# A hybrid attention and Mamba-2 block on 8 cores: earlier bank releases, group maxima a slot later, halo and dt bias first, the branch result reloaded in pieces, four output blocks on half the output weights

## The chip, the cores and the metric

One Trainium2 chip, 8 cores. Cores 2b and 2b+1 share batch element b: the even core computes its first 1024 tokens, the odd one its last 1024. Every core runs the same program on 2048 token rows, of which the last 1024 are its own; on the even core the first 1024 are zeros that stand for "no history". Nothing passes between cores. The metric is the device time of the slowest core, in microseconds (us), as a median of runs. Engines: PE (TensorE, matrix products), DVE (VectorE), ACT (ScalarE), POOL (GpSimd, which here also issues the weight DMAs) and SP (SyncE, which issues the other DMAs). PSUM, where PE writes, has 8 banks of 512 f32 columns; the code calls them bank(0) to bank(7).

## The reference, cut to what matters

```python
xn = rms_norm(h, norm_w)
q, k, v, z_attn, z_ssd, xbc, dt_raw, gate_logits = split(xn @ w_in)     # 2048 -> 24640 columns
q, k = partial_rope(q, positions), partial_rope(k, positions)           # first 32 of 128 dims of a head
# 3 head groups of 8 heads, (window, dilation) = (128,1), (512,4), (2048,16); per group out o_g and log-sum-exp l_g
attn = sum_g softmax_g(l_g) * o_g                                       # groups merged by their denominators
y_attn = (attn * silu(z_attn)) @ w_attn_br
xs, B, C = split(silu(depthwise_conv4(xbc)))                            # 4 taps back: a halo of 3 tokens
dt = softplus(dt_raw + dt_bias)                                         # then the chunked SSD scan, 8 groups of 8 heads
y = (ssd(xs, B, C, dt) + xs * d_skip) * silu(z_ssd)
y_ssd = rms_norm(y, ssd_norm_w) @ w_ssd_br                              # 4096 -> 2048
gates = sigmoid(gate_logits + gate_b)
h = h + (gates[0] * y_attn + gates[1] * y_ssd) @ w_out
return rms_norm(h, final_norm_w)
```

## The kernel before

Each engine has its own program, written out in order, and semaphores join them. `ev.sig(..., event)` marks an instruction's end as an event, `ev.at(event)` is waited for. Engines run strictly in order: what stands behind a waiting instruction waits too. Two lists give the order of the work on all engines: `ATT` (first step, attention, the first 8 gates, dt) and `PLAN` (the SSD part and the last 24 gates).

**First step** (`first_step`). The 16 blocks of 128 rows of x are loaded by SP into a ring of four. For block n, `xq` is the square on ACT (L1008) with the mean on DVE (L1287), `xr` the root on ACT (L1013) and the reciprocal and scaling on DVE (L1292, L1294, into a ring of three, `xsb`), `xt` 16 transposes on PE (L709) into banks 4, 5 or 6, 7, and `xe` the copy to `xnT` on ACT (L1018). Between them stand products that need only part of xnT: `za` units (L746, silu on ACT L1056), q and k units of the first attention step (L721), each followed by its `rope`.

**Attention** runs in slots. A slot is one projection unit of about 7 us on PE (q or k L721, v L735) into banks 0, 1 or 2, 3 in turn, then small steps of the softmax of the step before, on another index i each: `s1` (scores on PE L778, mask, maximum and its negative on DVE L1337 to L1352, exp on ACT L1074), `s2` one slot on (P transposed on PE L789, copied by ACT L1084), `s3` two slots on (P times V on PE L803, copied by ACT L1096, bank 6), and for the last group g = 0 `s4` (the groups' results merged on DVE L1385 to L1398) and `s5` (transposed on PE L813). With g = 0, `s2` also takes the maxima over the groups on DVE (L1359 to L1366), for which the statistics of the other groups come back by DMA (`mst<-Std`), and then their exp on ACT (L1087); `s3` the merge weights (L1371 to L1378). The rope of a q or k unit comes last in its slot on DVE: three products from PSUM (L1311 to L1313, event `turned`) and the sum into Qp or Kp (L1321, event `roped`); ACT copies the other half of the heads (L1040, event `qk copy`). There are four head blocks hb, each with g = 2, 1, 0.

**Banks.** On PE, `free[bank]` names the event that frees a bank, and `wait_bank` waits for it before the next product into it. A q or k unit's banks are freed by `roped`.

**SSD** (`PLAN`). For each of 8 groups: convolution inputs (L680, copied by ACT L1137, L1140, taps on DVE L1456), z units (L849), a gate unit, while the scan of the group before runs in between (`f1`, `f2`, `f3`). The c tile (i == 5) also makes 3 halo columns (L831) into bank 5, which ACT copies (L1129); `f1` then writes bank 5 (L901). Ahead of all this DVE adds the dt bias out of banks 0 and 2 (L1407). During the last 16 gates SP reloads the branch result from DRAM (`YGT`) into xnT and `YTb`.

**Branch products and output.** sa, sb and ab tiles, gates, merged into mT; then the output product (L970) in 8 blocks `tb` of 128 tokens by 4 pieces `n` of 512 columns, on 8 tiles of w_out, four early and four at the end; residual on DVE (L1553), norm, store.

## Time and profile before

| | |
|---|---|
| Time, median of 3 runs | 2710.81 us (2708.62 to 2843.16) |
| The profiled execution | 2718.61 us, its slowest core's span 2717.5 us |
| Spans of the 8 cores in it | 2687.7 to 2717.5 us |
| PE busy | 2487.7 us (92%) |
| DVE, ACT, POOL busy | 1596.8, 1288.3, 331.3 us |
| Mean granted TensorE clock, core 3 | 0.970 |

The rows below are of core 3, the slowest. In a row of the chain in time, or of a group, the figure in brackets is the engine's idle time just before, with the instruction that ended it. "PEclk" is the granted clock as a share of full speed.

### The profile page before, as it was taken

What the parts mean: (1) busy time and instruction counts of PE and PEld (TensorE: products, weight loads), DVE (VectorE), ACT (ScalarE), POOL (GpSimd) and SP (SyncE); (2) the same over time, 40 slices, a digit from 0 to 9 for tenths busy, and PEclk for the clock granted to TensorE, in tenths of its full rate; (3) what the DMA queues carried; (4) which work ended last, traced back from release to release, by engine and by line L of the source; (5) the groups of instructions that cost most, each with busy time, mean ns of one, the idle gap of its engine ahead of it and who ended that gap; (6) DMA issues with size and microseconds to landing.
All of it is one profiled execution on the core that took longest, in us unless ns stands there. A gap on an engine that the chain in (4) does not pass through costs nothing.

```text
span 2717.5 us, 45995 instructions; the slowest of 8 cores (2687.7 to 2717.5 us)
## 1 busy us (share of the span) xinstructions
PE 2487.7 (92%) x16234; PEld 1460.5 (54%) x16234; DVE 1596.8 (59%) x2196; ACT 1288.3 (47%) x2539; POOL 331.3 (12%) x317
## 2 busy tenths in 40 slices
PE   4899889979988997999999999999999979999988
PEld 3576556655664664464646464646464634444433
DVE  4546576666558644448787878787878734111123
ACT  5624324433433455447676767676767635000012
POOL 0000000000000001001111111111111112233300
PEclk8999999989999998999999999999999989999989
DMA  9523423423423357334444444444444499577663
GB/s 244 127 39 70 73 55 64 71 58 65 79 55 74 63 71 113 71 47 90 78 87 81 86 81 86 78 90 77 91 76 91 71 207 137 132 138 139 120 164 135
DMA packets 207143, 256.41 MB, mean 94 GB/s; under 512 B 120644, under 2 KB 164932, under 8 KB 192456
## 3 DMA queue, kind: packets, MB, share of 16 engines
q0 software_dynamic: 131472, 130.30, 33.5%
q1 hardware_dynamic: 74728, 122.25, 14.5%
q8 instruction: 136, 2.23, 0.3%
q10 hardware_dynamic: 720, 0.92, 0.2%
q14 instruction: 87, 0.71, 0.1%
HBM read 348.33 MB, written 35.39 MB: 141 GB/s over the span
## 4 chain that ended last, share of the span: by engine, by line
PE 61%; DVE 15%; issue 8%; ACT 7%; DMA 7%; SPq 1%; DVEq 1%; POOL 1%; ACTq 0%; POOLq 0%
PE ps L680 27%; PE ps L735 9%; PE ps L721 8%; PE ps L849 6%; DVE arena L1456 4%; PE ps L970 4%; PE ps L746 2%; ACT arena L1192 2%; DMA xnT<-w_o 2%; DMA Std<-arena 1%; DVE arena L1321 1%; DVE arena L1313 1%; DVE arena L1312 1%; DVE arena L1311 1%; ACT L1192 1%
## 5 line engine op out<-in xcount | busy, mean ns | idle before, releaser
L680 PE MATMUL ps<-xnT,wbf 128*128 128x512 bf16 x4352 | 977.7, 384 | 34.5 <-DMA wbf<-wt 14.5
L680 PEld LDWEIGHTS ps<-xnT,wbf 128*128 128x128 bf16 x4352 | 423.9, 99 | 544.4 <-issue 67.0
L721 PE MATMUL ps<-xnT,wbf 128*128 128x512 bf16 (+1 forms) x2048 | 443.4, 376 | 25.1 <-DVE arena L1321 24.7
L1456 DVE SCALAR_TENSOR_TENSOR arena<-arena,cst_s 128x1024 f32<-128x1024 f32 x264 | 345.2, 1307 | 44.8 <-ACT arena L1140 25.8
L721 PEld LDWEIGHTS ps<-xnT,wbf 128*128 128x128 bf16 x2048 | 194.3, 99 | 251.1 <-issue 42.5
L735 PE MATMUL ps<-wbf,xnT 128*128 128x256 bf16 x2368 | 274.3, 278 | 21.0 <-DVE arena L1321 20.9
L735 PEld LDWEIGHTS ps<-wbf,xnT 128*128 128x128 bf16 x2368 | 254.9, 124 | 34.9 <-issue 22.7
L1580 POOL DMA_DIRECT2D wbf<-wt x145 | 111.8, 771 | 1255.4 <-PE ps L721 522.1
L849 PE MATMUL ps<-wbf,xnT 128*128 128x256 bf16 x2048 | 228.8, 273 | 0.0
L1337 DVE TENSOR_TENSOR arena<-ps,arena 128x512 f32<-128x512 f32 (+1 forms) x96 | 66.0, 687 | 254.5 <-PE ps L778 254.4
L849 PEld LDWEIGHTS ps<-wbf,xnT 128*128 128x128 bf16 x2048 | 199.1, 98 | 23.4
L1242 ACT ACTIVATE arena<-arena 128x512 f32<-128x512 f32 x32 | 20.2, 630 | 358.6 <-DVE arena L1553 358.1
L1074 ACT ACTIVATE arena<-arena 64x128 bf16<-64x128 f32 (+1 forms) x256 | 113.8, 445 | 141.0 <-DVE arena L1352 140.9
L1040 ACT ACTIVATE arena<-ps 64x1024 bf16<-64x1024 f32 (+2 forms) x74 | 63.2, 867 | 222.9 <-PE ps L721 222.4
L680 PE MATMUL ps<-arena,wbf 128*128 128x512 bf16 x768 | 167.1, 379 | 0.0
L1192 ACT ACTIVATE arena<-arena 128x128 f32<-128x128 f32 x512 | 156.5, 388 | 0.7
L1483 DVE TENSOR_TENSOR arena<-arena 128x1024 bf16<-128x1024 f32 x64 | 78.4, 1225 | 121.5 <-ACT arena L1192 112.6
L1587 POOL CAST arena<-arena 128x512 bf16<-128x512 f32 x64 | 75.1, 1173 | 522.4 <-DVE arena L1517 522.4
L1538 DVE TENSOR_TENSOR arena<-ps,arena 128x1024 f32<-128x1024 f32 x16 | 19.6, 1225 | 190.3 <-PE ps L680 190.3
L680 PEld LDWEIGHTS ps<-arena,wbf 128*128 128x128 bf16 x768 | 75.1, 98 | 90.9 <-issue 0.6
L970 PE MATMUL ps<-xnT,arena 128*128 128x512 bf16 x512 | 113.4, 385 | 11.2 <-DMA xnT<-w_o 11.2
L1137 ACT ACTIVATE arena<-ps 128x1024 f32<-128x1024 f32 x88 | 89.4, 1016 | 68.0 <-PE ps L680 68.0
(168 smaller groups left out, 2980.5 us busy)
## 6 DMA issues: line engine op xcount, KB each, us to landing
wbf<-wt POOLq DMA_DIRECT2D x88, 1024.0 KB, 9.0
arena<-CSd SPq DMA_DIRECT2D x64, 512.0 KB, 3.9
wbf<-wt POOLq DMA_DIRECT2D x56, 512.0 KB, 7.4
arena<-x SPq DMA_DIRECT2D x24, 1024.0 KB, 8.6
Od<-arena SPq DMA_DIRECT2D x64, 128.0 KB, 2.5
arena<-Od SPq DMA_DIRECT2D x32, 256.0 KB, 3.3
Gd<-arena SPq DMA_DIRECT2D x32, 256.0 KB, 3.9
arena<-Gd SPq DMA_DIRECT2D x32, 256.0 KB, 8.6
```

Of the source, the lines that this page charges most:

```text
L680: ins = PE.matmul(out=bank(b0 + tt), lhsT=wb[:, kc, ct * 128:(ct + 1) * 128], rhs=rhs(koff + kc, tt), start=(first and kc == 0), stop=(las ...
L721: ins = PE.matmul(out=bank(b0 + j + n)[:, 0:t1 - t0], lhsT=wb[:, kc, ct * 128:(ct + 1) * 128], rhs=m.xnT[:, kc, t0:t1], start=(kc == 0), s ...
L735: ins = PE.matmul(out=oap, lhsT=m.xnT[:, kc, t0:t0 + d * 127 + 1:d], rhs=wb[:, kc, 0:256], start=(kc == 0), stop=(kc == KC - 1))
L849: ins = PE.matmul(out=bank(b0 + ci // 2)[:, (ci % 2) * 256:(ci % 2 + 1) * 256], lhsT=m.xnT[:, kc, t0:t0 + 128], rhs=wb[:, kc, 0:256], star ...
L970: ins = PE.matmul(out=bank(4 * (tb % 2) + n), lhsT=m.mT[:, kc, tb * 128:(tb + 1) * 128], rhs=wo_cols(m, kc, n * 512, 512), start=(kc == 0) ...
L1074: ins = A.activation(out=m.P[i % 2][0:nq, ln * nk:(ln + 1) * nk], in_=m.Sm[i % 2][0:nq, ln * nk:(ln + 1) * nk], func=AF.Exp, scale=SCALE, ...
L1137: A.activation(out=xr[:, 3:1027], in_=bank(b0, 2), func=AF.Copy).then_inc(*ev.sig("xbc_copied", "xr", g, i, h))
L1192: ins = A.activation(out=csb[:, j, :], in_=csb[:, j, :], func=AF.Exp, bias=m.nbias[:, c, g * 8 + j:g * 8 + j + 1])
L1456: V.scalar_tensor_tensor(out=m.cacc[k % 2], in0=m.xraw[h][:, t:t + 1024], scalar=cst[:, C_CW + cti * 4 + t:C_CW + cti * 4 + t + 1], in1=m. ...
L1483: V.tensor_tensor(out=m.MT[q % 2], in0=m.csb[q % 2], in1=m.CBm[q % 2].unsqueeze(1).to_broadcast([128, 8, 128]), op=ALU.mult).then_inc(*ev. ...
L1580: P.dma_start(out=m.W3[i % 3][:, 0:WT[i][3], 0:WCOLS[i]], in_=wt_src(m, i)).then_inc(*ev.sig("tile_landed%d" % (i % 3), "wbf", i, by=16))
L1587: P.tensor_copy(out=m.st_bf[q % 2], in_=m.st[g % 2]).then_inc(*ev.sig("state_cast", "st_bf", g, c))
```

## The change

It has seven parts.

1. **Square to its own buffer, first step reordered.** ACT's square writes `xjunk`, so that it waits for no transposes; DVE's scaling waits for them instead. za units stand earlier, transposes of a block stand a unit behind its scaling, and the first half of the low k blocks stands one unit earlier.
2. **Banks of q and k.** The first bank is freed by `turned` (the products), the second by `qk copy`; DVE no longer waits for `qk copy` ahead of its sum.
3. **Group maxima a slot on.** Maxima and gap exp move from `s2` to `s3`, the weights from `s3` to `s4`.
4. **Halo first, dt bias first.** PE makes the halo ahead of the c tile's own product; DVE adds the dt bias ahead of its wait for the last attention store.
5. **YGT reload by groups.** Seven DMAs of four tiles each behind gates 17 to 23, in place of two of eight and one of twelve behind gate 16.
6. **Output product.** Blocks 0 to 3 make their first two pieces on the first half of w_out, then their last two; banks by `o_bank`.
7. **xres in four buffers**: three loads and fnw are issued at once, the fourth when the branches are merged.

```diff
-        self.xres = [carve(79872 + i * 8192, [128, D], F32) for i in range(2)]
+        self.xres = [carve(o, [128, D], F32) for o in (79872, 88064, 0, 57344)]
...
+O_PIECES = [(_t, _k) for _h in range(2) for _t in range(4) for _k in (2 * _h, 2 * _h + 1)] + [(_t, _k) for _t in range(4, 8) for _k in range(4)]
+def o_bank(tb, n):
+    return (0, 4, 2, 6)[tb] + n % 2 if tb < 4 else 4 * (tb % 2) + n
...
-            if p == 16:
-                SP.wait_ge(*ev.at("halo mm", 7))
-                SP.wait_ge(*ev.at("YGT", 6, 7))
-                for q2 in range(2):
-                    SP.dma_start(out=m.xnT[:, q2 * 8:(q2 + 1) * 8, 0:NO], in_=m.YGT[q2 * 1024:(q2 + 1) * 1024, :].rearrange("(k p) t -> p k t", p=128),
...
-                SP.dma_start(out=m.YTb, in_=m.YGT[2048:3584, :].rearrange("(k p) t -> p k t", p=128)).then_inc(*ev.sig("ytb_landed", "YTb", by=16))
+            if p in (17, 18, 19, 20):
+                q4 = p - 17
+                if q4 == 0:
+                    SP.wait_ge(*ev.at("halo mm", 7))
+                    SP.wait_ge(*ev.at("YGT", 6, 7))
+                SP.dma_start(out=m.xnT[:, q4 * 4:(q4 + 1) * 4, 0:NO], in_=m.YGT[q4 * 512:(q4 + 1) * 512, :].rearrange("(k p) t -> p k t", p=128),
...
+            elif p in (21, 22, 23):
...
-            free[b0] = free[b0 + 1] = ("roped",) + it[1:]
+            free[b0], free[b0 + 1] = ("turned",) + it[1:], ("qk copy",) + it[1:]
...
             if i == 5:
                 wait_bank(5)
                 for kc in range(KC):
                     ins = PE.matmul(out=bank(5)[:, 256:259], ...)
                 ins.then_inc(*ev.sig("halo_done", "halo mm", g))
                 free[5] = ("halo copied", g)
+            b0 = 2 * SLOT[it]
+            wait_bank(b0, b0 + 1)
+            proj(it, wb, 16, ct, ..., b0, (0, 1))
...
-            if n >= 3:
-                A.wait_ge(*ev.at("xT", n - 3))
-            A.activation(out=m.xsb[n % 3], in_=m.xin[n % 4], func=AF.Square, accum_out=m.stat[:, n:n + 1])
+            if n:
+                A.wait_ge(*ev.at("x squared", n - 1))
+            A.activation(out=m.xjunk, in_=m.xin[n % 4], func=AF.Square, accum_out=m.stat[:, n:n + 1])
...
-            if g == 0:
-                A.wait_ge(*ev.at("max gaps", hb, i))      # at the end of s2; now at the end of s3, behind "o out"
...
-        elif kind == "s2" and it[2] == 0:
+        elif kind == "s3" and it[2] == 0:
...
-        elif kind == "s3" and it[2] == 0:
+        elif kind == "s4":
...
+    for c8 in range(2):
+        V.wait_ge(*ev.at("proj", "dt", c8))
+        V.tensor_tensor(out=m.dx[...], in0=bank(2 * SLOT["dt", c8])..., in1=cst[:, C_DTB:C_DTB + 64]..., op=ALU.add)
     V.wait_ge(*ev.at("ATd", 3))
...
-            P.wait_ge(*ev.at("xin", 2 * i + 3))
+            P.wait_ge(*ev.at("xin", 3 * i - 1))
```

Three places show what the order of instructions becomes. The lines of the changed kernel have other numbers: L709 is L735 there, L746 is L772, L721 is L747.

The first is PE in the first step, between the first four blocks' transposes and the last q or k unit of it. Transposes are x16 for a block, `wbf,xnT` x64 is a za unit, `xnT,wbf` x32 a q or k unit. Before:

```order
L709 MATMUL ps<-cbf,arena 128x128 x64
L746 MATMUL ps<-wbf,xnT 128x256 x64
L709 MATMUL ps<-cbf,arena 128x128 x64
L746 MATMUL ps<-wbf,xnT 128x256 x128
L709 MATMUL ps<-cbf,arena 128x128 x16
L746 MATMUL ps<-wbf,xnT 128x256 x64
```

and in the changed kernel:

```order
L735 MATMUL ps<-cbf,arena 128x128 x64
L772 MATMUL ps<-wbf,xnT 128x256 x64
L735 MATMUL ps<-cbf,arena 128x128 x16
L772 MATMUL ps<-wbf,xnT 128x256 x64
L735 MATMUL ps<-cbf,arena 128x128 x48
L772 MATMUL ps<-wbf,xnT 128x256 x128
```

The second za unit moved ahead of the transposes of blocks 5, 6 and 7, and the last two stand together behind them.

The second is DVE where the statistics of the other groups come back (`stats_landed`), in the slots of i = 1 and 2 of (hb 0, g 0). L1337 to L1352 before are L1362 to L1377 now (scores and maximum), L1311 to L1321 are L1337 to L1346 (rope). Before:

```order
L1337 TENSOR_TENSOR arena<-ps,arena 128x512 [waits scored,exp_done]
L1345 TENSOR_REDUCE arena<-arena 128x2 [waits score_out]
L1352 TENSOR_SCALAR arena<-arena 128x2 [waits score_max]
L1359 TENSOR_TENSOR arena<-arena 128x16 [waits stats_landed]
L1361 TENSOR_TENSOR arena<-arena 128x2 [waits max_of_two]
L1365 TENSOR_TENSOR arena<-arena 128x2 [waits max_of_three]
L1366 TENSOR_TENSOR arena<-arena 128x4
L1311 TENSOR_TENSOR arena<-ps,arena 64x1024 [waits projected,roped]
L1312 TENSOR_TENSOR arena<-ps,arena 32x1024
L1313 TENSOR_TENSOR arena<-ps,arena 32x1024
L1321 TENSOR_TENSOR arena<-arena 64x1024 [waits rope_products,qk_copied]
```

and in the changed kernel:

```order
L1337 TENSOR_TENSOR arena<-ps,arena 64x1024 [waits projected,roped]
L1338 TENSOR_TENSOR arena<-ps,arena 32x1024
L1339 TENSOR_TENSOR arena<-ps,arena 32x1024
L1346 TENSOR_TENSOR arena<-arena 64x1024 [waits rope_products]
L1362 TENSOR_TENSOR arena<-ps,arena 128x512 [waits scored,exp_done]
L1370 TENSOR_REDUCE arena<-arena 128x2 [waits score_out]
L1377 TENSOR_SCALAR arena<-arena 128x2 [waits score_max]
L1384 TENSOR_TENSOR arena<-arena 128x16 [waits stats_landed]
L1386 TENSOR_TENSOR arena<-arena 128x2 [waits max_of_two]
L1390 TENSOR_TENSOR arena<-arena 128x2 [waits max_of_three]
L1391 TENSOR_TENSOR arena<-arena 128x4
```

The wait for the statistics moved behind one rope and one more s1.

The third is SP behind gates 16 to 21 (`Gd<-arena` stores a gate, `arena<-CSd` loads scan decays). Before:

```order
L616 DMA Gd<-arena 128x1024 [waits gate_done]
L622 DMA xnT<-YGT 128x8x1024 [waits halo_done,y_stored]
L622 DMA xnT<-YGT 128x8x1024
L629 DMA arena<-YGT 128x12x1024 [waits conv_tap,silu_done,to_token_major,history_state]
L589 DMA arena<-CSd 128x1024 [waits m_done]
L616 DMA Gd<-arena 128x1024 [waits gate_done] x2
```

and in the changed kernel:

```order
L630 DMA Gd<-arena 128x1024 [waits gate_done]
L637 DMA xnT<-YGT 128x4x1024 [waits halo_done,y_stored]
L630 DMA Gd<-arena 128x1024 [waits gate_done]
L637 DMA xnT<-YGT 128x4x1024
L603 DMA arena<-CSd 128x1024 [waits m_done]
L630 DMA Gd<-arena 128x1024 [waits gate_done]
```

One piece of the reload now stands between two gate stores.

## Rows read from the trace of the kernel before

**Rows 1.** The page, part 1: busy us, share of the span, instructions.

```profile
PE 2487.7 (92%) x16234; PEld 1460.5 (54%) x16234; DVE 1596.8 (59%) x2196; ACT 1288.3 (47%) x2539; POOL 331.3 (12%) x317
```

**Rows 2.** PE's waits, whole span: total us, times, longest.

```profile
PE ps L721 <- DVE arena L1321: 24.7, 9, 4.0
PE ps L735 <- DVE arena L1321: 20.9, 7, 4.8
...
PE ps L803 <- ACT arena L1096: 15.0, 4, 6.2
```

**Rows 3.** Timeline, first step (start us, us, engine line, count [idle before <- releaser]).

```profile
48.68 1.90 ACT L1008 ACTIVATE arena<-arena 128x2048 bf16<-128x2048 f32 x1
...
55.78 1.87 PE L709 MATMUL ps<-cbf,arena 128*128 128x128 bf16 x16 [7.24 <-DVE arena L1294]
...
67.58 16.34 PE L746 MATMUL ps<-wbf,xnT 128*128 128x256 bf16 x128 [2.44 <-ACT xnT L1018]
...
155.56 28.14 PE L735 MATMUL ps<-wbf,xnT 128*128 128x256 bf16 x256
```

**Rows 4.** Stretches: us, PE busy (instructions), PEclk, DMA share, GB/s.

```profile
46.00:156.00 110.00, 83.56 (x584) 0.88 0.54 125
```

**Rows 5.** Timeline where the group statistics land, hb 0.

```profile
328.66 0.17 DVE L1359 TENSOR_TENSOR arena<-arena 128x16 f32<-128x16 f32 x1 [10.77 <-DMA arena<-Std]
...
330.20 0.58 PE L803 MATMUL ps<-arena 128*128 128x128 bf16 x4 [6.25 <-ACT arena L1096]
...
335.46 8.57 PE L735 MATMUL ps<-wbf,xnT 128*128 128x256 bf16 x64 [4.68 <-DVE arena L1321]
```

**Rows 6.** The same place for hb 1: the unit behind it.

```profile
556.21 9.12 PE L735 MATMUL ps<-wbf,xnT 128*128 128x256 bf16 x64 [4.58 <-DVE arena L1321]
```

**Rows 7.** Timeline of PE in four successive rope slots, hb 0.

```profile
379.60 8.60 PE L721 MATMUL ps<-xnT,wbf 128*128 128x512 bf16 x32 [3.99 <-DVE arena L1321]
...
410.26 0.61 PE L778 MATMUL ps<-arena 128*64 128x128 bf16 x4 [2.56 <-DVE arena L1321]
```

**Rows 8.** DVE in the same slots, 367 to 411 us: timeline, then its largest group of waits.

```profile
408.03 1.87 DVE L1321 TENSOR_TENSOR arena<-arena 64x1024 bf16<-64x1024 f32 x1 [0.17 <-DVE arena L1313]
...
DVE arena L1337 <- PE ps L778: 1.9, 1, 1.9
```

**Rows 9.** Timeline from the last attention step into the SSD part.

```profile
1077.84 0.06 DVE L1401 MEMSET arena<- 128x3 f32 x1 [9.90 <-DMA ATd<-arena]
...
1080.38 16.68 PE L680 MATMUL ps<-xnT,wbf 128*128 128x512 bf16 x64 [11.91 <-DVE arena L1407]
...
1086.76 1.23 DVE L1417 TENSOR_TENSOR arena<-arena,stat 128x1024 f32<-128x1024 f32 x1 [0.17 <-DVE arena L1414]
...
1096.89 1.88 PE L858 MATMUL ps<-arena,cst_s 128*128 128x512 f32 x4
```

**Rows 10.** Timeline around the halo copy, group 1 of the scan.

```profile
1371.49 0.17 ACT L1129 ACTIVATE arena<-ps 128x3 f32<-128x3 f32 x1 [4.24 <-DVE arena L1456]
```

**Rows 11.** Timeline behind gate 16.

```profile
2175.88 7.15 SPq L629 DMA_DIRECT2D arena<-YGT  x1
...
2201.47 9.02 PE L680 MATMUL ps<-xnT,wbf 128*128 128x512 bf16 x32 [14.03 <-DMA wbf<-wt]
...
2215.79 8.69 PE L680 MATMUL ps<-xnT,wbf 128*128 128x512 bf16 x32 [4.86 <-ACT arena L1219]
```

**Rows 12.** Weight tile issued at 2176.10: issue to landing.

```profile
DMA to landing us min/median/max: 25.0/25.0/25.0
```

**Rows 13.** Stretches, all engines' busy time, PEclk, DMA share, GB/s.

```profile
2185.00:2210.00 25.00, 10.97 (x50) 4.61 (x49) 3.76 (x5) 0.00 (x0) 2.19 (x2) 0.73 1.10 258
2240.00:2260.00 20.00, 20.00 (x113) 9.51 (x112) 11.72 (x15) 13.69 (x28) 5.71 (x6) 1.00 1.04 143
```

**Rows 14.** Output product, 2564 to 2718 us: timeline.

```profile
2584.74 13.98 PE L970 MATMUL ps<-xnT,arena 128*128 128x512 bf16 x64
...
2609.89 99.39 PE L970 MATMUL ps<-xnT,arena 128*128 128x512 bf16 x448 [11.18 <-DMA xnT<-w_o]
```

More of the change, by code:

```diff
@@ L315, in first_step @@
             out.append(("rope",) + u[1:])
-    for p in prev:
-        out += x("e", p)
+    assert not prev
+    for n in there:
+        out += x("e", n)
+    klo = klo[1:]
     for u in klo + v:
@@ L649, in store, with load @@
                      ).then_inc(*ev.sig("out_stored%d" % (tb % 2), "out", tb, n, by=16))
-    for tb in range(8):
-        if tb >= 2:
-            SP.wait_ge(*ev.at("o scaled", tb - 2, 1))
-        SP.dma_start(out=m.xres[tb % 2], in_=m.x[(T - NO) + tb * 128:(T - NO) + (tb + 1) * 128, :],
-                     ).then_inc(*ev.sig("x_landed%d" % (tb % 2), "xres", tb, by=16))
-        if tb == 0:
-            SP.dma_start(out=m.fnw_b, in_=m.fnw_d[:, :]).then_inc(*ev.sig("fnw_landed", "fnw", by=16))
-        else:
-            store(tb - 1, 0)
-            store(tb - 1, 1)
+    def load(tb):
+        if tb >= 4:
+            SP.wait_ge(*ev.at("o scaled", tb - 4, 1))
+        elif tb == 3:
+            SP.wait_ge(*ev.at("merged", 15))
+        SP.dma_start(out=m.xres[tb % 4], in_=m.x[(T - NO) + tb * 128:(T - NO) + (tb + 1) * 128, :],
+                     ).then_inc(*ev.sig("x_landed%d" % (tb % 4), "xres", tb, by=16))
+    load(0)
+    load(1)
+    load(2)
+    SP.dma_start(out=m.fnw_b, in_=m.fnw_d[:, :]).then_inc(*ev.sig("fnw_landed", "fnw", by=16))
+    load(3)
+    for tb in range(7):
+        store(tb, 0)
+        store(tb, 1)
+        if tb < 4:
+            load(tb + 4)
     store(7, 0)
@@ L965, in pe_program, with o_proj @@
             free[b0] = free[b0 + 1] = ("u1", dp * 2 + ct)
-    def o_proj(tb, ns, k0, k1):
-        for n in ns:
-            for kc in range(k0, k1):
-                ins = PE.matmul(out=bank(4 * (tb % 2) + n), lhsT=m.mT[:, kc, tb * 128:(tb + 1) * 128], rhs=wo_cols(m, kc, n * 512, 512),
-                                start=(kc == 0), stop=(kc == KC - 1))
-            if k1 == KC:
-                ins.then_inc(*ev.sig("projected", "proj", "o", tb, n))
-                free[4 * (tb % 2) + n] = ("res", tb, n)
+    def o_proj(tb, n, k0, k1):
+        b = o_bank(tb, n)
+        if k0 == 0:
+            wait_bank(b)
+        for kc in range(k0, k1):
+            ins = PE.matmul(out=bank(b), lhsT=m.mT[:, kc, tb * 128:(tb + 1) * 128], rhs=wo_cols(m, kc, n * 512, 512), start=(kc == 0), stop=(kc == KC - 1))
+        if k1 == KC:
+            ins.then_inc(*ev.sig("projected", "proj", "o", tb, n))
+            free[b] = ("res", tb, n)
     PE.wait_ge(*ev.at("merged", 13))
@@ L1096, in act_program @@
             A.activation(out=m.Ob[i % 2][0:nq, 0:w], in_=bank(6)[0:nq, 0:w], func=AF.Copy).then_inc(*ev.sig("o_out", "o out", hb, g, i))
+            if g == 0:
+                A.wait_ge(*ev.at("max gaps", hb, i))
+                A.activation(out=m.ex[i % 2], in_=m.ex[i % 2], func=AF.Exp, scale=SCALE).then_inc(*ev.sig("gaps_exp", "gap exp", hb, i))
         elif kind == "s5":
@@ L1404, in dve_program @@
     V.tensor_scalar(out=m.Aneg, in0=m.Aneg, scalar1=-1.0, scalar2=None, op0=ALU.mult).then_inc(*ev.sig("a_neg", "Aneg"))
-    for c8 in range(2):
-        V.wait_ge(*ev.at("proj", "dt", c8))
-        V.tensor_tensor(out=m.dx[:, c8 * 8:(c8 + 1) * 8, :], in0=bank(2 * SLOT["dt", c8]).rearrange("p (c h) -> p c h", c=8),
-                        in1=cst[:, C_DTB:C_DTB + 64].unsqueeze(1).to_broadcast([128, 8, 64]), op=ALU.add).then_inc(*ev.sig("dt_biased", "dt biased", c8))
     V.wait_ge(*ev.at("dt biased", 1))
@@ L1546, in dve_program @@
     V.wait_ge(*ev.at("merged", 15))
[L1547 to L1549 removed]
+    for tb, n in O_PIECES:
+        xr = m.xres[tb % 4]
+        ss4, ss2 = m.stat[:, 40 + 4 * (tb % 4):44 + 4 * (tb % 4)], m.stat[:, 56 + tb % 4:57 + tb % 4]
         V.wait_ge(*ev.at("xres", tb))
[L1551 to L1553 removed]
+        V.wait_ge(*ev.at("proj", "o", tb, n))
+        V.tensor_tensor(out=xr[:, n * 512:(n + 1) * 512], in0=bank(o_bank(tb, n)), in1=xr[:, n * 512:(n + 1) * 512], op=ALU.add).then_inc(*ev.sig("residual_added", "res", tb, n))
+        if n < 3:
+            continue
         V.wait_ge(*ev.at("o squared", tb, 3))
@@ L1598, in pool_program @@
                 w_dma(free + 3)
-            free = used.get(("halo mm", it[1]) if it[0] == "conv" and it[2] == 5 else ("proj",) + it)
+            free = used.get(("proj",) + it)
         if it[0] == "f1":
```

120 lines of the change are left out of this document (58 added, 62 removed).

## The prediction

> **What bounds the kernel now.** I read first the page's busy times: PE is busy 2487.7 of 2717.5 us, the next engine 1596.8 [rows 1]. So at most 230 us are idle on the bound engine, and a gain can only be a wait of PE that goes, with the slow products behind it; what another engine saves counts only there. PE's own waits say which ones this change touches [rows 2]: DVE's rope sum L1321 ends 24.7 + 20.9 us of them, the copy of P times V L1096 15.0. The rest I took place by place from the timeline. Behind a longer wait the granted clock is at its lower level, 1.2 GHz: the unit after the 4.68 us wait took 8.57 us [rows 5], four units without a wait 28.14 us, or 7.04 each [rows 3]. So a wait costs itself and some 1.5 us more. I count on core 3.
>
> **The change part by part.**
>
> *First step.* From 46 to 156 us PE is busy 83.6 of 110 us, at clock 0.88 [rows 4]. Two chains matter. ACT cannot square block 5 before 48.68, since the silu of the first za unit stands ahead of it, and from there to the copy of block 7 it takes until 67.58 [rows 3]. Neither is moved. What is moved is the work of PE: the second za unit now runs inside that stretch, where PE waited 7.24 us once and 2.44 once. From 67.6 on PE has left 8 units of 7.04 and 8 blocks of transposes, 1.87 us each at the lower clock, so 0.94: 56.3 + 7.5 = 63.8, which ends at 131.4. In this part transposes stand a unit behind their scaling, and I followed ACT and DVE through it by their durations and found both near full but ahead; I add 4 us for what they are late, and the v units begin at 135.4 in place of 155.56 [rows 3]. **Gain 20**, bounds 8 (ACT late at every pair) and 24 (no wait left). Taking x blocks and the second weight tile at once costs DMA time only ahead of 46 us, where block 5 has over 8 us to spare.
>
> *Group maxima.* DVE stood 10.77 us before the statistics landed; ACT's gap exp waited behind it, ACT's copy L1096 behind that, PE 6.25 us, and then, since the rope was late too, 4.68 us more, with 1.5 us of lower clock [rows 5]: 12.4 us in hb 0. In the change DVE does a rope (5.8 us) and one more s1 ahead of the wait, and PE's unit behind it is a v unit, whose banks that rope has already freed. DVE then waits some 3 us for the same landing, ahead of anything PE needs. hb 1 shows the same, 4.58 us and 9.12 against 7.04 [rows 6]; hb 3 has gates there in place of ropes. Over all the L1096 waits sum to 15.0 [rows 2], the second wait comes three times (4.68, 4.58 and about 4.6), the lower clock too (1.5, 2.1 and about 2): 15.0 + 13.9 + 5.6 = **35**, bounds 28 (DVE's 3 us reach PE) and 37.
>
> *Banks of q and k.* The release moves ahead of the sum L1321, 1.87 us plus 0.17 [rows 8]. It looks worth 2 us for each of 13 waits (9 + 7 of [rows 2], less the three of the maxima). But in the slots where it is waited for, DVE is full: from 367 to 411 us it waits for PE only 1.9 us, all at the start, and its sum ends at 409.9 [rows 8]. PE would start its unit at 377.5 and not 379.60, and then wait that much longer at the scores of the next step (410.26), which still need `roped` [rows 7]. Moreover the later weights (some 1.4 us) now stand in the slot of that s1, ahead of the rope that frees the next v unit's bank. I take **0**, bounds -3 and +10 over the three head blocks.
>
> *dt bias first.* DVE held the bank until the last attention store landed at 1077.8; PE waited 11.91 us and its two units took 16.68 in place of 14.1 [rows 9]. Now the bank is free as soon as the last merge is done, near 1068.6, and the two units end by 1084. But the next product needs `da`, and that chain begins with the same landing: DVE's L1417 ended at 1088.0 and moves ahead only by the two bias adds, 1.3 us, to 1086.7. PE's sums start there in place of 1096.89 [rows 9]: 10.2, less 0.8 for the halo columns, which now wait for an exp of bank 5. **Gain 9.4**, bounds 7 and 12. What is late next: `da`, some 3 us.
>
> *Halo first.* ACT's halo copy at 1371.49 had waited 4.24 us for the taps of the tile before (L1456 on DVE), not for PE's columns, and f1 on PE waits for the copy [rows 10]. The columns come 7 us earlier and the copy does not. **0**, bounds -1 and +7.
>
> *YGT reload.* 7 MB went out at once behind gate 16; SP sat 7.15 us in the issue of the last piece, the weight tile issued at 2176.10 landed after 25.0 us, and PE waited 14.03 and 4.86 us, with 3.6 us of lower clock: 22.5 us [rows 11, 12]. Now each gate slot of 7.4 us carries 1 MB of it beside a gate tile (0.5), a gate store and half a scan load (0.5): 2 MB in 7.4 us is 270 GB/s, against 258 moved in the crowded stretch and 143 in the quiet one [rows 13]. So the stretch is just over what was seen: 2 MB at 258 takes 7.8 us, 0.4 us a slot for 7 slots, and each tile is held up by one piece. I leave 5.5 us of waits. **Gain 17**, bounds 3 (all 7 slots bound by DMA at the DMA share of 1.04 to 1.10, where the reload's own time cannot be hidden) and 21.
> The Trainium skill ("DMA: Bandwidth & Descriptors", Queues, rings and completion order) says that each DMA engine goes round the queues that have work, a packet at a time. By that a tile is slowed only while a piece of the reload is in flight, so pieces should help by more the shorter they are; the sum would stay near 17, and a 25.0 us landing under a full queue agrees with it.
>
> *Output product.* Its first 64 products end at 2598.7 and it waited 11.18 us for w_o, then 3.4 us of lower clock [rows 14]. Now 128 products (28.0 us at 13.98 for 64) need only the first half, until 2612.7. But SP issues two more MB of x in that stretch, at about 258 GB/s [rows 13] 8 us of DMA, so that w_o lands near 2617 and not 2609.9. PE waits 4.5 us in place of 11.18 and the lower clock stays in part: the last 384 products (84 us) end at 2702.5 in place of 2709.3. **Gain 6**, bounds 1 (w_o later by 13) and 14.
>
> **Sum.** 20 + 35 + 0 + 9.4 + 0 + 17 + 6 = 87. The profiled execution took 2718.61, so 2631; it stands 7.8 us above the median of the runs before, so I predict 2624 for a median. All seven bounds at once would be 43 and 125.
>
> **The rivals.**
>
> *A. DMA and ACT take back the ends.* If the reload keeps the gates DMA-bound (gain 3), the last half of w_o comes later (1), and the first step is bound by ACT (8 to 12), it leaves 35 + 9.4 + 3 + 1 + 10 = 58: 2653. For it: DMA share at 1.04 already in the quiet stretch [rows 13]. Against it: 115 GB/s more were moved at nearly the same share, so the share isn't the limit.
>
> *B. The bank release pays in full.* If DVE catches up in the rope slots, 13 waits of 2 us and their lower clock go: 26 + 10 more, 2588. For it: 45.6 us stand at L1321 [rows 2]. Against it: DVE's own row, full from 367 on [rows 8].
>
> *C. Slower.* Every piece of the reload sits in SP's queue ahead of the next gate's store; that store frees the only gate buffer, and ACT's copy behind it frees PE's banks. If each of the 7 pieces held its gate as the 3 MB piece did (25.0 us for a tile in place of some 8, so 17), that is 119 - 22.5 = 96 us against a gain of 70 elsewhere: 2737. It decides from 13 us a piece on. Against it: at the 258 GB/s of that stretch a piece is in flight for 4 us [rows 13].
>
> *D. Part of the change does nothing.* That holds for the halo and the bank release in my own sum; if the statistics wait moved to PE as well, 35 would shrink to some 10: 2649.
>
> **How the numbers follow.** Mine 0.60, with a range of its own from 2606 to 2645. A 0.19, B 0.08, C 0.02, D 0.08, smaller mixes of these 0.03. The range from 2598 to 2655 takes in A and D and the upper half of B. A measurement of this kernel tells about 2% from no change, which is 2656.6: mine, B and most of A and D lie below it, so faster 0.87, same 0.11, slower 0.02.
>
> **What would show it.** v units of the first step begin near 135 us. No L803 wait on L1096 above 1 us in the first three g = 0 steps, and DVE waits there for the statistics for some 3 us. L721 waits on DVE (the products then) persist in the rope slots, with the one at the scores longer than 2.56. PE's f32 sums start near 10 us nearer to the ATd landing. L901 still waits some 2 us in each scan group. Gate tiles land in 8 to 14 us, with PE waits under 8 us in all. One w_o wait of 3 to 7 us. It would be wrong if DVE's 3 us reached PE, if ACT's gap exp held up a q or k copy, now a bank's release of its own, or if the gates ran at over 8.5 us a slot.

## The result, and the profile after

The changed kernel took 0.9754 of the time of before (95% interval 0.9726 to 0.9782): 2644.5 us against 2711.2. Its median over four runs reads 2741.62 us only because one die was held at a lower clock in two of them; the comparisons here leave such runs out. Predicted were 2624 us, 2598 to 2655. The side and the range held; the gain was 67 us from run to run and 73.9 us from profile to profile (2718.61 to 2644.67), where the sum said 87. Some luck is in it: 2644.5 lies at the edge of the forecast's own narrower range (2606 to 2645) and nearer to the rivals A (2653) and D (2649), of which neither holds as a whole, and two of the errors below cancel.

The page of the changed kernel, part 1, to be held against [rows 1], for its slowest core, again core 3:

```profile
PE 2470.3 (93%) x16234; PEld 1453.6 (55%) x16234; DVE 1599.0 (60%) x2196; ACT 1287.9 (49%) x2539; POOL 331.3 (13%) x317
```

PE is 17.4 us less busy for the same 16234 products, which is lower clock that went, and 56.5 us less idle. Its waits (total us, times, longest), against [rows 2]:

```profile
PE ps L747 <- DVE arena L1339: 19.8, 9, 3.3
...
PE ps L706 <- DMA wbf<-wt: 16.5, 4, 6.1
PE ps L804 <- DVE arena L1346: 16.4, 6, 5.2
...
PE ps L829 <- ACT arena L1115: 0.8, 2, 0.4
```

L803's 15.0 us of before became L829's 0.8, as forecast, while DVE waits 4.0 to 4.2 us for the statistics in each of the first three head blocks. The rope's 24.7 + 20.9 us, with 5.5 more at the scores, became 19.8 at the banks and 16.4 at the scores. The weight tiles of the gates cost 16.5 us, 14.5 in before; I had left 5.5.

One core at a time misleads here, because the cores differ in when a DMA lands. So I took six marks in the timelines of all eight cores of each profile and averaged them: the first v unit, the scores of index i = 4 of the last attention step, the first product of f1, the sum of squares spread ahead of the first sb tile (L949 before, L975 after), the first output product, and the end. Each column is the us from one mark to the next.

| kernel | first step | attention | dt, prep | scan, gates | branches | output | end |
|---|---|---|---|---|---|---|---|
| before | 154.6 | 850.9 | 192.8 | 1109.8 | 264.1 | 129.4 | 2701.7 |
| changed | 138.9 | 821.9 | 182.2 | 1106.6 | 264.2 | 119.6 | 2633.4 |
| changed, again | 139.9 | 820.5 | 182.0 | 1106.0 | 264.2 | 120.8 | 2633.4 |
| gain | 15.7 | 29.0 | 10.6 | 3.2 | 0 | 9.8 | 68.3 |
| predicted | 20 | 35 | 9.4 | 17 | 0 | 6 | 87 |

The kernel before has one profile here, of 2718.6 us, while its median on the chips used below lies between 2698 and 2721; on one of them it was 56 us above the changed kernel and not 67. So the row of gains, attention above all, can be off by several us on its side of before.

The largest miss stands in one column: 3 us where 17 were promised. The timeline of PE in the gates (start, us, line, [idle before <- releaser]), to be held against [rows 11]:

```profile
2135.85 7.07 PE L706 MATMUL ps<-xnT,wbf 128*128 128x512 bf16 x32 [3.57 <-DMA wbf<-wt]
...
2148.89 9.92 PE L706 MATMUL ps<-xnT,wbf 128*128 128x512 bf16 x32 [5.47 <-DMA wbf<-wt]
...
2175.35 7.07 PE L706 MATMUL ps<-xnT,wbf 128*128 128x512 bf16 x32 [1.35 <-DMA wbf<-wt]
...
2188.98 8.66 PE L706 MATMUL ps<-xnT,wbf 128*128 128x512 bf16 x32 [6.06 <-DMA wbf<-wt]
```

Two waits of 14.03 and 4.86 us turned into four of 1.4 to 6.1, and the lower clock behind the two longest remains: 9.92 and 8.66 us for a unit of 7.07. Why, the DMA view of that stretch says (2120 to 2190 us; queue: packets, MB, share of 16 engines' time; then issues, KB each, median us to landing):

```profile
q1 hardware_dynamic: 5301, 11.31, 59.2%
q0 software_dynamic: 14568, 3.70, 57.5%
...
wbf<-wt POOLq DMA_DIRECT2D x8, 512.0 KB, 16.0
```

q0 carries the weight tiles, q1 all that SP issues. A MB of weight tiles took 0.575 x 70 / 3.70 = 10.9 us of all 16 engines, a MB of the rest 0.592 x 70 / 11.31 = 3.7 us. The tiles travel in packets of 254 bytes, 44 ns each; the others' packets have 2.1 KB and take 125 ns. So a MB of tiles has 3 times the price. How much of that is the packets' size, the same queue of the kernel before shows over 500 to 900 us, where the tiles have 256 columns and not 128 (packets, MB, share):

```profile
q0 software_dynamic: 2304, 16.78, 25.1%
```

There the packets have 7.3 KB and a MB takes 0.251 x 400 / 16.78 = 6.0 us. Size accounts for 10.9 against 6.0. What is left, 6.0 against 3.7, is not parted by any run: POOL's queue, or the cast from f32 in DRAM to bf16 on the way. The Trainium skill ("DMA: Bandwidth & Descriptors", Specifications) puts the least transfer for line rate at 512 B. By that rule packets of 254 bytes are dear per byte, and the trace agrees, for that part of the price.

### The profile page after: what moved, and what is told of

Its sections match the earlier page's. It is cut to its first block, busy times and chain, and to the rows that moved or that the text cites. A ratio compares the mean times of both kernels' runs of the same rounds, so it can differ in the third digit from the quotient of the medians.

```text
span 2643.6 us, 45982 instructions; the slowest of 8 cores (2621.0 to 2643.6 us)
## 1 busy us (share of the span) xinstructions
PE 2470.3 (93%) x16234; PEld 1453.6 (55%) x16234; DVE 1599.0 (60%) x2196; ACT 1287.9 (49%) x2539; POOL 331.3 (13%) x317
## 4 chain that ended last, share of the span: by engine, by line
PE 60%; DVE 15%; ACT 8%; issue 8%; DMA 7%; DVEq 1%; POOL 1%; SPq 0%; ACTq 0%; POOLq 0%
PE ps L706 23%; PE ps L747 11%; PE ps L761 9%; PE ps L875 7%; DVE arena L1479 4%; PE ps L998 3%; ACT arena L1216 2%; DMA xnT<-w_o 2%; PE ps L772 2%; DMA Gd<-arena 2%; DMA wbf<-wt 1%; ACT L1216 1%; DVE arena L1453 1%; PE ps L908 1%; DVE arena L1346 1%
## 5 line engine op out<-in xcount | busy, mean ns | idle before, releaser
L706 PE MATMUL ps<-xnT,wbf 128*128 128x512 bf16 x4352 | 969.2, 382 | 20.1 <-DMA wbf<-wt 16.5
L747 PE MATMUL ps<-xnT,wbf 128*128 128x512 bf16 (+1 forms) x2048 | 446.5, 378 | 19.8 <-DVE arena L1339 19.8
L747 PEld LDWEIGHTS ps<-xnT,wbf 128*128 128x128 bf16 x2048 | 195.1, 100 | 247.6 <-issue 40.6
L761 PE MATMUL ps<-wbf,xnT 128*128 128x256 bf16 x2368 | 265.0, 273 | 0.5 <-ACT arena L1062 0.4
L875 PE MATMUL ps<-wbf,xnT 128*128 128x256 bf16 x2048 | 228.8, 273 | 0.0
L1362 DVE TENSOR_TENSOR arena<-ps,arena 128x512 f32<-128x512 f32 (+1 forms) x96 | 66.0, 687 | 231.6 <-PE ps L804 231.2
```

The costliest lines, as they stand in the source:

```text
L706: ins = PE.matmul(out=bank(b0 + tt), lhsT=wb[:, kc, ct * 128:(ct + 1) * 128], rhs=rhs(koff + kc, tt), start=(first and kc == 0), stop=(las ...
L747: ins = PE.matmul(out=bank(b0 + j + n)[:, 0:t1 - t0], lhsT=wb[:, kc, ct * 128:(ct + 1) * 128], rhs=m.xnT[:, kc, t0:t1], start=(kc == 0), s ...
L761: ins = PE.matmul(out=oap, lhsT=m.xnT[:, kc, t0:t0 + d * 127 + 1:d], rhs=wb[:, kc, 0:256], start=(kc == 0), stop=(kc == KC - 1))
L875: ins = PE.matmul(out=bank(b0 + ci // 2)[:, (ci % 2) * 256:(ci % 2 + 1) * 256], lhsT=m.xnT[:, kc, t0:t0 + 128], rhs=wb[:, kc, 0:256], star ...
```

## The experiments

Each kernel is the changed kernel with one part undone or moved. Where a stage is given it is the mean over eight cores, as in the table, and is compared with the mean of the changed kernel's two profiles. The changed kernel itself was run again, as a mark on the chip of three of the others (maxima, banks, first step); the rest ran on chips where only the kernel before stood beside them.

> The changed kernel as it is, as the mark for the other kernels of this chip. Ratio to before 0.975 as measured first (0.9726 to 0.9782), about 2652 us where before takes 2720; in its trace the same waits at the gates, 14 to 20 us on weight tiles.

Measured: 2642.1 us, where before took 2698 on that chip, ratio 0.979 from these; its stages are in the table and repeat to 1.4 us. On core 1, its slowest, the gates wait 17.0 us on weight tiles.

### The reload of the branch result

**As before**: one edit, the three DMAs behind gate 16 again.

```diff
-            if p in (17, 18, 19, 20):
+            if p == 16:
+                for q2 in range(2):
+                    SP.dma_start(out=m.xnT[:, q2 * 8:(q2 + 1) * 8, 0:NO], in_=m.YGT[...])
+                SP.dma_start(out=m.YTb, in_=m.YGT[2048:3584, :]...)
```

> The changed kernel with one part undone: the branch result is reloaded again in three DMAs behind gate 16. Theory P, the prediction: pieces are worth 17 us, since each piece holds up only its own weight tile; this kernel takes 2661 us and its gates wait over 30 us on weight tiles. Theory Q, read off the trace of the changed kernel: over 2120 to 2190 us the weight tiles took 57.5% of all 16 DMA engines' time for 3.70 MB and the other queue 59.2% for 11.31 MB, so a gate slot with a piece asks for about 11 us of DMA in a slot of 7.4 us, and what is asked in all does not change by cutting it: this kernel takes 2647 us (2644 to 2650), its gates losing some 2 us more than the 20 or so that the changed kernel loses.

Measured: 2648.2, 2649.5, 2651.7 and 2683.3 us, ratio to before 0.9772 (0.9714 to 0.983), in which the last run weighs; it alone is not explained. Scan and gates take 1111.9 us against 1106.3: 5.6 us. The single wait on a tile is back, 14.07 us on core 2, its slowest. So the pieces are worth some 6 us and not 17; theory Q (2644 to 2650) is near, theory P (2661) falls. This is one profile, and the scan stage of kernels with the pieces spreads from 1103.5 to 1108.0, so the 6 can be 4 to 8.

**In 14 pieces** of 0.5 MB behind gates 17 to 30.

```diff
-            if p in (17, 18, 19, 20):
+            if 17 <= p <= 24:
+                SP.dma_start(out=m.xnT[:, q2 * 2:(q2 + 1) * 2, 0:NO], ...)   # q2 = p - 17
+            elif 25 <= p <= 30:
+                SP.dma_start(out=m.YTb[:, q2 * 2:(q2 + 1) * 2, :], ...)      # q2 = p - 25
```

> The changed kernel with the reload in 14 pieces of 0.5 MB behind gates 17 to 30. Theory Q (total DMA time bounds the gates): only what is free in the later slots can be used; there the DMA share was 0.82 to 1.12, so 6 to 9 us of the 26 us of reload are hidden: 2637 us (2633 to 2641). Theory P (a tile is late only by the piece in flight with it): a piece of 2 us of DMA holds its tile by less than the tile is ahead, no gate waits: 2625 us. A third, R: tiles are late because POOL issues them late, behind its casts that wait for DVE (L1633 <- DVE 8 to 10 us in the slots of the waits): pieces matter little, 2643 us.

Measured: ratio 0.9707 (0.9688 to 0.9726), 2638.0 to 2644.0 us, scan and gates 1098.9 us: 7.4 us less than the changed kernel, in Q's 6 to 9. Four waits on tiles are left on core 6, its slowest, none above 1.46 us; on the other cores they reach 3.0. These pieces are shorter and also spread over 14 gates in place of 7, and no run parts the two.

**None**: the floor. The branch product reads other resident data for these 28 of its 32 tiles, so only the time says something.

```diff
-    PE.wait_ge(*ev.at("YT"))
-            PE.wait_ge(*ev.at("YTb"))
-    buf, j = (m.xnT, kc) if kc < 16 else (m.YTb, kc - 16) if kc < 28 else (m.YT7, kc - 28)
+    buf, j = (m.xnT, kc) if kc < 16 else (m.YT7, kc % 4) if kc < 28 else (m.YT7, kc - 28)
```

> The changed kernel without any reload of the branch result: the branch product reads other resident data for those parts, so only the time is of use. It is the floor of what the reload costs. Theory Q: no gate waits on a weight tile for more than 1 us, 2623 us (2620 to 2627), which puts the price of the reload in the changed kernel at 20 to 22 us. Theory R: waits of 10 us or more stay in the gates, 2635 us or more.

Measured: 2623.3 and 2624.5 us, scan and gates 1087.7 us, no wait on a weight tile in the gates: the reload cost the changed kernel 18.6 us. Its DMA view over the same 70 us:

```profile
q0 software_dynamic: 18692, 4.75, 72.1%
q1 hardware_dynamic: 2127, 5.11, 25.5%
...
wbf<-wt POOLq DMA_DIRECT2D x10, 512.0 KB, 7.8
```

With no reload at all the gates keep the DMA engines at 98%, 72% for the tiles alone, and a tile lands in 7.8 us. Theory R, that POOL issues the tiles late, falls: the same issues behind the same casts were in time.

**Early**: the first 4 MB ahead of the gates, behind the last product that reads the first half of xnT; the last 3 MB in six pieces behind every second gate.

```diff
+        if it[0] in ("z", "conv") and it[1] == 7 and PLAN.index(it) > PLAN.index(("conv", 7, 3, 0)):
+            q4 = XT_AFTER.index(it)
+            if q4 == 0:
+                SP.wait_ge(*ev.at("proj", "conv", 7, 3, 0))
+            SP.dma_start(out=m.xnT[:, q4 * 4:(q4 + 1) * 4, 0:NO], in_=m.YGT[q4 * 512:(q4 + 1) * 512, :]...)
...
-            elif p in (21, 22, 23):
+            if p in (17, 19, 21, 23, 25, 27):
+                SP.dma_start(out=m.YTb[:, q2 * 2:(q2 + 1) * 2, :], ...)      # q2 = (p - 17) // 2
```

> The changed kernel with the first 4 MB of the reload moved ahead of the gates, one piece of 1 MB behind each of the four units that follow the last product of the first half of xnT (there the DMA share is 0.38 to 0.47), and the last 3 MB in six pieces of 0.5 MB behind every second gate from 17 to 27. Theory Q: 15 us of DMA time go to a stretch that has over 25 us free, and the gates keep 11 us over 11 slots: PE waits on weight tiles for under 4 us in place of 16.5, and with the lower clock gone 2628 us (2624 to 2633). Theory R (late issue on POOL): the waits at the gates stay above 10 us, 2640 us or more.

Measured: ratio 0.9653 (0.9636 to 0.9671), its interval wholly below that of the changed kernel, though that one was measured on other chips; in us it is 2624.1 to 2628.6, against 2648.2 or more for the old reload on the same chip. Scan and gates take 1089.2 us, 1.5 above the floor. No core waits more than once in the gates for a tile, at most 3.4 us. On core 3 that wait is where the early pieces are:

```profile
2103.04 7.07 PE L705 MATMUL ps<-xnT,wbf 128*128 128x512 bf16 x32 [2.06 <-DMA wbf<-wt]
```

and two stretches show where the DMA went (us, PE, PEld, DVE, ACT, POOL busy, PEclk, DMA share, GB/s):

```profile
2068.00:2110.00 42.00, 39.85 (x335) 29.09 (x334) 27.74 (x33) 24.90 (x49) 9.13 (x8) 1.00 0.85 174
2120.00:2190.00 70.00, 70.00 (x376) 33.06 (x375) 37.16 (x48) 42.02 (x89) 19.55 (x20) 1.00 1.11 183
```

The stretch ahead of the gates, at 0.38 in the changed kernel (2050 to 2110 us), takes the 4 MB at 0.85; in the gates PE is busy 70.00 of 70 us. A share of 1.11 still goes without a wait, 1.17 was the share of the changed kernel, with 16.5 us of them. Neither is a fixed limit: with 14 pieces, core 2 shows 1.27 from 2145 to 2215 us.

### Attention: maxima and banks

**Maxima back in s2.** On DVE the maxima and the merge weights stand a slot earlier, on ACT the gap exp is at the end of s2 again.

```diff
-        elif kind == "s3" and it[2] == 0:
+        elif kind == "s2" and it[2] == 0:
...
-        elif kind == "s4":
+        elif kind == "s3" and it[2] == 0:
```

> The changed kernel with the group maxima back in s2 (with gap exp, and the weights in s3). Theory P, the prediction: 35 us go (28 to 37), ratio to the changed kernel 1.013; the three waits of 4.5 to 6.3 us on ACT's copy of P times V, and the longer ones of 4.6 us at the v unit behind, are there again. Rival M: since q and k banks are now free at the products, DVE has caught up part of the lateness by then, and the second wait (4.6 us, and its lower clock) does not come back: 20 us, ratio 1.008.

Measured: 2656.9 us (2647.4 to 2658.6) against 2642.1 on the same chip: 15 us, ratio 1.006, below theory P's 35 and rival M's 20. Attention takes 831.4 us against 821.2: 10.2. Core 1, its slowest, has the waits (DVE, then PE):

```profile
312.45 0.17 DVE L1384 TENSOR_TENSOR arena<-arena 128x16 f32<-128x16 f32 x1 [11.37 <-DMA arena<-Std]
```

```profile
314.00 0.59 PE L829 MATMUL ps<-arena 128*128 128x128 bf16 x4 [6.96 <-ACT arena L1118]
317.13 9.68 PE L761 MATMUL ps<-wbf,xnT 128*128 128x256 bf16 x64 [2.55 <-DVE arena L1339]
```

The first wait is all there, three times, 15.8 us in all. The second, 4.68 us in [rows 5], is 2.55: the v unit now follows the rope's products and not its sum. Why the mean isn't 35 the cores say, one by one. The table has DVE's waits for the statistics in the first three head blocks, and attention in this kernel; the changed kernel's takes 819.9 to 824.2 us on every core of its two profiles.

| cores | DVE's waits, us | attention, us |
|---|---|---|
| 1 | 11.4, 9.4, 8.3 | 848.7 |
| 0, 2, 5, 7 | longest 9.3 to 11.1, no core long in all three | 833.5 to 835.9 |
| 3, 4, 6 | none above 4.7 | 819.8 to 822.6 |

So three long waits cost 27 us, one or two some 14, short ones nothing: only where the wait is long does it reach PE. Before is like this too: 10.77 us on its core 3 [rows 5], but 4.30 on core 7 and 4.97 on core 0.

**Banks free at the rope's sum again.**

```diff
-            free[b0], free[b0 + 1] = ("turned",) + it[1:], ("qk copy",) + it[1:]
+            free[b0] = free[b0 + 1] = ("roped",) + it[1:]
...
+            V.wait_ge(*ev.at("qk copy", *key))
```

> The changed kernel with the banks of q and k free at the rope's sum again. Theory P: DVE is full in the rope slots, so 0 us (-3 to +10), ratio 1.000 to the changed kernel; the wait at the score products, 5.2 us in the changed kernel, goes back to some 2.5 us and the two waits for banks ahead of it grow by 2 us each. Rival B: 13 waits grow by 2 us each and nothing else shrinks: 26 to 36 us, ratio 1.010 to 1.014.

Measured: 2655.0 us (2654.2 to 2655.6) against 2642.1 on the same chip: 13 us, ratio 1.005. Attention takes 833.1, so 11.9, much the same on every core (831.5 to 835.0), and 2.4 go in the first step. My 0 falls; rival B has the sign and half the size. PE in the rope slots of hb 0, first as the changed kernel has it (core 3), then with the banks held (core 1, its slowest):

```profile
349.01 7.07 PE L747 MATMUL ps<-xnT,wbf 128*128 128x512 bf16 x32 [1.89 <-DVE arena L1339]
...
360.53 9.81 PE L747 MATMUL ps<-xnT,wbf 128*128 128x512 bf16 x32 [3.34 <-DVE arena L1339]
382.16 0.60 PE L804 MATMUL ps<-arena 128*64 128x128 bf16 x4 [4.59 <-DVE arena L1346]
```

```profile
354.10 9.93 PE L747 MATMUL ps<-xnT,wbf 128*128 128x512 bf16 x32 [4.02 <-DVE arena L1347]
365.62 7.07 PE L747 MATMUL ps<-xnT,wbf 128*128 128x512 bf16 x32 [1.03 <-DVE arena L1347]
375.48 7.07 PE L747 MATMUL ps<-xnT,wbf 128*128 128x512 bf16 x32 [2.46 <-DVE arena L1347]
385.39 0.38 PE L804 MATMUL ps<-arena 128*64 128x128 bf16 x4 [2.84 <-DVE arena L1347]
397.51 8.78 PE L761 MATMUL ps<-wbf,xnT 128*128 128x256 bf16 x64 [3.71 <-DVE arena L1347]
```

Up to the scores the wait does what I said: DVE is full, and what the banks save the scores take, 1.89 + 3.34 + 4.59 = 9.8 us against 4.02 + 1.03 + 2.46 + 2.84 = 10.4. The fifth wait makes the difference. It stands behind the scores, at the next v unit: 3.71 us and 1.7 of lower clock, and in the changed kernel it is gone, since that unit needs the products of the last rope, and ACT's copy, but not the sum. Over the whole span of core 3 the waits at banks, scores and v units are 29.9 + 10.7 + 9.8 us with the banks held, and 19.8 + 16.4 + 0.4 in the changed kernel: of 13.8 us, 9.4 are at the v units. I had followed the slots only to the scores, though the timeline of before has this wait, as in hb 1:

```profile
642.22 8.77 PE L735 MATMUL ps<-wbf,xnT 128*128 128x256 bf16 x64 [2.57 <-DVE arena L1321]
```

**Both undone.**

```diff
-            free[b0], free[b0 + 1] = ("turned",) + it[1:], ("qk copy",) + it[1:]
+            free[b0] = free[b0 + 1] = ("roped",) + it[1:]
...
-        elif kind == "s3" and it[2] == 0:
+        elif kind == "s2" and it[2] == 0:
```

> The changed kernel with both the group maxima and the bank release of q and k as before. Singly undone, they cost, as a mean over the eight cores up to the first scores of the last attention step, 10.5 and 11 to 14 us. Theory S (shared work): the second wait behind the late statistics (4.6 to 4.8 us and its lower clock, in two or three head blocks) goes with either edit, so both together cost more than the sum of the two: 29 us, which is what attention gained in all (44.7 less 15.7 of the first step), end at 2662 us against 2633 (means over the cores). Theory A (they add): 22 to 24 us, 2656 us. Theory P, the prediction (35 for the maxima alone, 0 for the banks): 35 us, 2668 us.

Measured: 2678.1 us, ratio to before 0.9892 (0.986 to 0.9923). The scores of i = 4 of the last attention step start at 988.7 us against 960.6: 28.1 us, near theory S's 29; the end, 2659.0 against 2633.4, lies halfway between S (2662) and A (2656). So with old banks the maxima are worth 28.1 - 14.3 = 13.8 us, with old maxima the banks 28.1 - 10.2 = 17.9, and 3.6 us are shared, which with one profile of each kernel and cores that differ by which statistics are late is a sign and not a proof. The profile (core 6) repeats before, 6.28 and 4.68 us:

```profile
316.76 0.58 PE L829 MATMUL ps<-arena 128*128 128x128 bf16 x4 [6.28 <-ACT arena L1118]
322.02 8.91 PE L761 MATMUL ps<-wbf,xnT 128*128 128x256 bf16 x64 [4.68 <-DVE arena L1347]
```

### First step, halo, output

**First step as before**, with the banks of the change.

```diff
-    out += x("qr", 4) + [za[0]] + x("t", 4) + x("qr", 5) + x("q", 6) + x("e", 4) + x("r", 6) + x("qr", 7) + [za[2]]
+    out += x("qr", 4) + [za[0]] + x("t", 4) + x("qrt", 5) + x("q", 6) + x("e", 4) + x("rt", 6) + x("q", 7) + ...
...
-            A.activation(out=m.xjunk, in_=m.xin[n % 4], func=AF.Square, ...)
+            A.activation(out=m.xsb[n % 3], in_=m.xin[n % 4], func=AF.Square, ...)
```

DVE's scaling no longer waits for the transposes, and the weight tiles are issued behind the same x blocks as before.

> The changed kernel with the first step as before (square into xsb, old order of units and transposes, x blocks as before). Prediction: 20 us go, ratio 1.0076. Reading of the changed kernel's trace: v units began 14.2 us earlier than before (141.38 against 155.56), since waits of 2.3 to 2.6 us stayed at five places and the lower clock behind them; if nothing later depends on it, 14 us go, ratio 1.0054, and the v units begin at 155 to 156 us again. If a later wait (the statistics, the dt bias) absorbs a part, less than 12.

Measured: 2654.3 us against 2642.1 on the same chip, 12 us. The v units begin at 154.8 against 139.4, 15.4 us, of which 13.3 are left at the end. The gain is real and kept. With the old banks as well it is 154.6 - 141.8 = 12.8.

**Halo behind its tile's product.**

```diff
+            proj(it, wb, 16, ct, ..., b0, (0, 1))
             if i == 5:
                 wait_bank(5)
                 for kc in range(KC):
                     ins = PE.matmul(out=bank(5)[:, 256:259], ...)
```

ACT's waits and the release of the c tile's weights go back with it.

> The changed kernel with the halo columns behind the c tile's own product again. Prediction: 0 us. Theory H: from the first scan step to the end of the gates the changed kernel with the old reload takes 1111.9 us, the kernel before 1109.8 (means over the cores), so the halo ahead of the product costs 2 us in place of gaining: this kernel is 2 us faster (1 to 4), the waits on L1180's silu are back at 7 in place of 9 to 12. Rival: the 2 us come from the shift of the whole plan against the DMAs, and this kernel takes what the changed kernel takes.

Measured: ratio 0.9749 (0.9729 to 0.9768), as the changed kernel's. Scan and gates take 1104.2 us, 2.1 less than the changed kernel and so in theory H's 1 to 4, but inside the 1103.5 to 1108.0 of kernels with the halo first; and on its slowest core PE waited for the silu (L1180 in the changed kernel) 9 times, not 7. So theory H isn't shown; 0 with 2 us to either side is what the runs bear.

**Output pieces in their old order**, xres still in four buffers.

```diff
-O_PIECES = [(_t, _k) for _h in range(2) for _t in range(4) for _k in (2 * _h, 2 * _h + 1)] + ...
+O_PIECES = [(0, 0), (0, 1), (1, 0), (1, 1), (0, 2), (0, 3), (1, 2), (1, 3)] + ...
-    return (0, 4, 2, 6)[tb] + n % 2 if tb < 4 else 4 * (tb % 2) + n
+    return 4 * (tb % 2) + n
```

> The changed kernel with the pieces of the output product in their old order (blocks 0 and 1 alone on the first half of w_out), but with xres in its four buffers. The changed kernel gained 9.8 us here (mean over the cores, from the start of the output product to the end), 6 were predicted. Theory P: the order carries it, through the wait for the second half of w_out: 9 to 10 us are lost, the wait is 9 us or more and the product behind it runs at the lower clock for over 2 us. Rival X: the loads of x ahead, which no longer stand behind stores, carry half of it: 4 to 6 us are lost. With three loads of x at once the second half of w_out lands no earlier than before, so a wait above 11.2 us would say that these loads hold it up.

Measured: ratio 0.9808 (0.9785 to 0.9832). The output takes 135.3 us against 120.2, and 129.4 before: 15 us lost, where theory P had 9 to 10 and rival X 4 to 6. Its slowest core:

```profile
2517.87 13.76 PE L998 MATMUL ps<-xnT,arena 128*128 128x512 bf16 x62
2548.34 98.95 PE L998 MATMUL ps<-xnT,arena 128*128 128x512 bf16 x439 [16.70 <-DMA xnT<-w_o]
```

This wait is 14.1 us as a mean of the cores, 8.1 in before, and 0.5 in the changed kernel (2.51 on core 3). Before has the same order of pieces, so I put the 6 us between 8.1 and 14.1 down to the loads of x, a little below the 8 that I worked out from their 2 MB: on core 3 the SP queue moves 5.24 MB around the start of the output product, and in before 3.2. No run undid the buffers of x alone. The order of the pieces is worth 15 and covers that.

### A version that goes further

The early reload, and the halo behind its product.

> The changed kernel with the early reload (4 MB ahead of the gates, the rest in six pieces) and the halo columns behind the c tile's product again. If the two add, the ratio to before is that of the early reload, 0.9653, less 2 to 4 us for the halo: 0.964 (0.962 to 0.966), some 2613 us where before takes 2710. If the halo's 2 to 4 us were only a shift against the DMAs, it stays at 0.965. Gates wait under 2 us on weight tiles.

Measured: ratio 0.972 (0.9666 to 0.9775), where 0.964 was expected, with runs at 2619.6, 2620.3, 2644.3 and 2649.2 us. The profiled one, 2644.3, shows a granted clock of 0.81, between the two levels, on core 3 from 390 to 520 us, where every unit took 8.58 us with PE hardly ever idle, and 1.00 on core 4, which ends at 2608.4; on core 4 of the early reload alone the end is 2612.9. Whether the halo adds anything is open. The early reload alone, 0.9653, is the version that is shown to beat both the kernel before and the changed one.

## Why the prediction was right or wrong

**Reload, 17: the step that failed.** "2 MB in 7.4 us is 270 GB/s, against 258 moved in the crowded stretch" took a MB for a MB. The tiles take three times the DMA time of a MB of reload, so GB/s depends on the mixture. In time: without reload a gate slot asks for 0.98 of the engines; a piece of 1.05 MB at 3.7 us adds 3.8 of 7.4 us, 0.52, in all 1.50, and the stretch moved 1.17. Seven slots stretched by 1.50/1.17 are 7 x 7.4 x 0.28 = 15 us, against 16.5 us of waits measured. That is an estimate after the fact, since 1.17 is the share of this very stretch; with the 1.27 of the 14 pieces it would be 9. The DMA share of [rows 13], 1.04 in the quiet stretch, said that little was free even there; I set it aside in rival A with "the share isn't the limit". Rival A's 3 us for this term was nearer: 3.2 in the table, 5.6 from the run with the old reload.

**Maxima, 35, and banks, 0: the sum was 35, the runs gave 28 to 29.** Maxima alone are 10 to 14. I added the waits of core 3, whose statistics landed late in each block, and multiplied the second wait and its clock by three. On a core like that the price nearly holds, 27 us on core 1 of the run with the old maxima; but in hb 2 of before DVE's wait is 2.4 us or less on five of the eight cores. The time is that of the slowest core, and that run lost 15 us, not 27: from the last attention step to the end of the gates its core 1 took 11 us less (182.2 + 1102.4) than core 1 of the changed kernel on that chip (186.4 + 1109.4). Whether later waits absorbed these or cores just differ is open. The banks' 0 is wrong: 12 to 16 us in attention, against my bound of +10. The step that failed is "It looks worth 2 us ... and then wait that much longer at the scores": it is right up to the scores, but the fifth wait of the slot group (2.57 us and the lower clock) goes. Rival B named the gain, though at 36 us. That 35 and 0 came out near the sum measured is luck: one term was too high by more than 20 us, the other too low by 12 to 16.

**First step, 20: 15.7, the mechanism right.** The za unit filled the 7.24 us wait. What was mis-sized is the tail: I put 4 us on waits and none on clock. From 68.13 to 141.38 us it took 73.3 us in place of 63.8 (timeline of PE in the changed kernel):

```profile
68.13 16.28 PE L772 MATMUL ps<-wbf,xnT 128*128 128x256 bf16 x128 [2.44 <-ACT xnT L1040]
...
104.09 1.05 PE L735 MATMUL ps<-cbf,arena 128*128 128x128 bf16 x16 [2.30 <-ACT xnT L1040]
...
124.67 16.88 PE L747 MATMUL ps<-xnT,wbf 128*128 128x512 bf16 x64 [2.48 <-DVE arena L1339]
```

The two pairs of units ran 16.28 and 16.88 us in place of 14.1 behind waits of 2.4 and 2.5 us: 5.0 us of lower clock that the sum left out. The waits behind 68.13 sum to some 5 where I had 4.

**dt bias, 9.4: 10.6.** Late next was `da`, as said; I put 3 us on it, and the same timeline has 3.91:

```profile
1033.77 2.43 PE L884 MATMUL ps<-arena,cst_s 128*128 128x512 f32 x4 [3.91 <-DVE arena L1440]
```

**Halo, 0:** held within 2 us. PE's waits on the halo copy stay, 13.8 us in 7 times (15.1 before), as said.

**Output, 6: 9.8.** The x loads do hold w_out up, but the 128 products hid nearly all of it: 0.5 us of wait in the mean where I had put 4.5. The lower clock behind it is left on core 3 alone, where the last 384 products took 84.7 us against 83.0 on core 1.

The errors had one sign but for two small ones: 87 less 68.3 is 13.8 from the reload, 6.0 from attention and 4.3 from the first step, less 1.2 and 3.8 from dt and output, with 0.4 of rounding. Rival C's path is there but cheap: ACT waited up to 8.88 us for a gate's store in that stretch, and PE only 0.3 us for ACT's copy behind it, where it had waited 4.86 us in before [rows 11].
